# Hybrid decoder layer: the opening's first slab products at later w_ada chunks, and another home for the norm factor of tile 6

**Trace summary.** How to read it: one execution, slowest core, us unless ns; L and a number is a source line. 1 busy time by engine, 2 the same in 40 slices (tenths; PEclk the granted TensorE clock), 3 DMA queues, 4 the chain that set the end, 5 groups by cost and what they waited for, 6 DMA issues and landing times.

```text
span 666.6 us, 11627 instructions; the slowest of 8 cores (663.4 to 666.6 us)
## 1 busy us (share of the span) xinstructions
PE 535.3 (80%) x3752; PEld 267.9 (40%) x3752; DVE 476.8 (72%) x811; ACT 311.3 (47%) x694; POOL 53.4 (8%) x94
## 2 busy tenths in 40 slices
PE   1111115289999999999999999999998999999992
PEld 1111112144544447644455554544443444444440
DVE  1000000059999979999999899999999657848877
ACT  1111111128312148652999997999959226012211
POOL 2211112101000000000000000000021000000000
PEclk9999999569999989999999999999999999999996
DMA  8999999999934594334525987357549891171623
GB/s 134 182 182 181 183 185 185 183 251 219 170 67 88 85 143 91 65 64 79 112 44 96 157 151 128 64 96 121 102 69 156 156 314 65 74 242 63 231 85 126
DMA packets 19195, 89.84 MB, mean 135 GB/s; under 512 B 2208, under 2 KB 2368, under 8 KB 12352
## 3 DMA queue, kind: packets, MB, share of 16 engines
q0 software_dynamic: 13440, 75.54, 60.0%
q1 hardware_dynamic: 5696, 13.57, 6.3%
HBM read 139.06 MB, written 8.79 MB: 222 GB/s over the span
## 4 chain that ended last, share of the span: by engine, by line
PE 60%; DMA 21%; issue 7%; ACT 6%; DVE 5%; POOL 0%; DVEq 0%; ACTq 0%; POOLq 0%
PE psf L749 36%; PE psf L929 17%; DMA wb<-wada 14%; DMA wres<-wslabs 4%; DVE vT L1260 3%; DMA wb<-wslabs 2%; PE psf L795 2%; PE psf L861 1%; PE psf L849 1%; ACT P L1053 1%; PE psf L762 1%; ACT L1053 1%; PE psf L873 1%; ACT Pb L1063 1%; PE psf L901 1%
## 5 line engine op out<-in xcount | busy, mean ns | idle before, releaser
L749 PE MATMUL psf<-hT,wb 128*128 128x512 bf16 (+1 forms) x1344 | 263.8, 352 | 2.6 <-DMA wb<-wslabs 1.4
L1260 DVE SCALAR_TENSOR_TENSOR vT<-uT,cpk,vT 128x512 f32<-128x512 f32 x300 | 206.8, 747 | 3.2 <-ACT vT L1028 1.0
L749 PEld LDWEIGHTS psf<-hT,wb 128*128 128x128 bf16 x1344 | 115.0, 98 | 133.6 <-issue 7.6
L749 PE MATMUL psf<-chl,wb 128*128 128x2 bf16 x768 | 23.4, 164 | 97.0 <-DMA wb<-wada 97.0
L1165 DVE COPY mtmp<-psf 128x2 f32<-128x2 f32 x16 | 2.6, 160 | 120.4 <-PE psf L749 120.4
L964 ACT ACTIVATE hT<-xst,modT,s1T 128x544 bf16<-128x544 f32 (+1 forms) x32 | 26.8, 864 | 111.3 <-DVE s1T L1170 66.7
L749 PEld LDWEIGHTS psf<-chl,wb 128*128 128x128 bf16 x768 | 22.3, 101 | 102.1 <-issue 100.7
L929 PE MATMUL psf<-woutb,yTa 128*128 128x512 bf16 x256 | 61.1, 379 | 0.3 <-DVE sgcT L1321 0.3
L929 PE MATMUL psf<-woutb,sgcT 128*128 128x512 bf16 x256 | 61.1, 379 | 0.0
L1053 ACT ACTIVATE P<-psf,nm 128x161 f32<-128x161 f32 x128 | 48.8, 397 | 4.7 <-DVE nm L1268 4.1
L1063 ACT ACTIVATE Pb<-P,rden 128x160 bf16<-128x160 f32 x128 | 44.3, 424 | 1.0 <-PE psf L861 1.0
(11 more groups left out here) (145 smaller groups left out, 641.9 us busy)
## 6 DMA issues: line engine op xcount, KB each, us to landing
wb<-wada POOLq DMA_DIRECT2D x24, 1024.0 KB, 19.5
wb<-wslabs POOLq DMA_DIRECT2D x19, 1024.0 KB, 11.9
woutb<-wout POOLq DMA_DIRECT2D x16, 512.0 KB, 15.1
vT<-xs SPq DMA_DIRECT2D x7, 1024.0 KB, 10.6
out<-vT POOLq DMA_DIRECT2D x6, 1024.0 KB, 4.9
xst<-xT POOLq DMA_DIRECT2D x8, 608.0 KB, 33.4
xst<-xT POOLq DMA_DIRECT2D x8, 544.0 KB, 21.8
wres<-wslabs POOLq DMA_DIRECT2D x2, 1024.0 KB, 28.2
```

What stands on the lines that cost most here:

```text
L749: ins = e.matmul(out, lhsT=l, rhs=r, start=(i == 0), stop=(i == len(pairs) - 1))
L1260: e.scalar_tensor_tensor(out=acc[:, lo:lo + n], in0=ub[:, 2 + j + lo:2 + j + lo + n], scalar=cpk[:, C_CW + r * 31 + j:C_CW + r * 31 + j + ...
```

**Timings so far.**

| what | value |
|---|---|
| time, median of 3 runs | 671.01 us (670.36 to 671.14) |
| the profiled execution's own time | 668.16 us |
| its span, slowest core | 666.6 us (cores: 663.4 to 666.6) |
| mean granted clock of TensorE, by core | 0.968 to 0.973 |
| PE busy | 535.3 us (80%) |
| DVE busy | 476.8 us (72%) |
| ACT busy | 311.3 us (47%) |
| chain that ended last: PE / DMA / issue / ACT / DVE | 60% / 21% / 7% / 6% / 5% |

**Reference program.**

```python
c_act = jax.nn.silu(c)
mod = (c_act @ w_ada + b_ada)[:, None, :]          # 2048 -> 3 * 2048
shift, scale, gate = jnp.split(mod, 3, axis=-1)
h = x * (1.0 + scale) + shift
proj = h @ w_in                                     # 2048 -> 5632
q, k, v, g_attn, glu_a, glu_b, g_conv = jnp.split(proj, SPLIT_POINTS, axis=-1)
y_attn = banded_sink_attention(q, k, v, rel_bias, sinks) * silu(g_attn)
y_conv = conformer_conv(glu_a, glu_b, ...) * silu(g_conv)   # GLU, 31 taps, norm, silu, w_pw
y = jnp.concatenate([y_attn, y_conv], axis=-1) @ w_out
x = layer_norm(ALPHA * x + gate * y, ln_g, ln_b)
```

**Modification.** The first slab's products: 10 (blocks 0 to 4) after chunk 13, 18 (blocks 5 to 13) after chunk 14, then 2 after chunk 15 and 2 behind the loop; before, 22 after chunk 11 and then 2 each time. `FO` of tile 6 waits for the mean but not for `SQ`, and writes its result to the home of tile 0 (`xh`), once tile 0 has been stored; `FP` of tile 6 reads there and writes back to tile 6. The reciprocal of sd moves from `FO` to the first `FP`, in all tiles. Five numbers of the cost table behind `stage_order` change as well.

```diff
-              ... NMN=0.25, FO=2.5, FP=1.25,
+              ... NMN=0.25, FO=2.35, FP=1.3,
-TABLE_US, HOP, STEP, MB_US, X_US = 1.28, 0.35, 0.18, 3.1, 1.6
+TABLE_US, HOP, STEP, MB_US, X_US = 1.28, 0.35, 0.18, 3.1, 1.9
...
         if k == "FO":
-            return [("SQ", n), ("bc2",), ("TM", 15)]
+            return [("NMN" if n == 6 else "SQ", n), ("bc2",), ("TM", 15)]
         if k == "FP":
-            return [("FO", n // 2)]
+            return [("FO", n // 2), ("SQ", n // 2)]
...
-    ahead_us = dict(S=0.4, TP=0.4, PV=0.4, LS=0.4, PW=4.0, ...)
+    ahead_us = dict(S=0.4, TP=0.4, PV=0.4, LS=0.4, PW=1.0, ...)
...
-        fin[row] = clock[eng] + (2.0 if eng == "dma" else 6.0 if eng == "sp" else 0.0)
+        fin[row] = clock[eng] + (3.2 if eng == "dma" else 6.0 if eng == "sp" else 0.0)
...
-            def first_products(kc):
-                e.wait_ge(s_h, kc + 1)
-                for k, u in enumerate(FIRST):
-                    ins = e.matmul(psf[:, k * 512:(k + 1) * 512], lhsT=wg0[:, kc, k * 128:(k + 1) * 128],
-                                   rhs=hT[:, kc, col(0):col(0) + 512], start=(kc == 0), stop=(kc == KC - 1), skip_group_check=True)
-                    if kc == KC - 1:
-                        ins.then_inc(s_unit, 1)
+            def first_products(slab, blocks):
+                for kc in blocks:
+                    e.wait_ge(s_h, kc + 1)
+                    for k, u in enumerate(FIRST):
+                        if u[1] != slab:
+                            continue
+                        ins = e.matmul(psf[:, k * 512:(k + 1) * 512], lhsT=wres[slab][:, kc, (k % 2) * 128:(k % 2 + 1) * 128],
+                                       rhs=hT[:, kc, col(0):col(0) + 512], start=(kc == 0), stop=(kc == KC - 1),
+                                       skip_group_check=True)
+                        if kc == KC - 1:
+                            ins.then_inc(s_unit, 1)
...
-                if j == 11:
+                if j == 13:
                     e.wait_ge(d_res[0], 16)
                     e.wait_ge(s_ebv, 1)
-                    for kc in range(10):
-                        first_products(kc)
-                if j >= 11:
-                    first_products(j - 1)
+                    first_products(0, range(5))
+                if j == 14:
+                    first_products(0, range(5, 14))
+                if j >= 15:
+                    first_products(0, range(j - 1, j))
...
                 elif kind == "FO":
                     t8 = row[1]
                     i2 = t8 % 2
-                    e.wait_ge(s_sd4, t8 + 1)
-                    e.reciprocal(out=sd[:, i2:i2 + 1], in_=sd[:, i2:i2 + 1]).then_inc(s_og, 1)
                     e.wait_ge(s_nm, t8 + 1)
-                    e.wait_ge(s_sq, t8 + 1)
+                    if t8 == 6:
+                        e.wait_ge(d_out[0], 16)
+                    else:
+                        e.wait_ge(s_sq, t8 + 1)
...
-                    e.scalar_tensor_tensor(out=tile_at(t8, 0, D), in0=tile_at(t8, 0, D), scalar=nmean[:, i2:i2 + 1],
-                                           in1=rows(lng_bc, 0, D), op0=ALU.add, op1=ALU.mult).then_inc(s_og, 1)
+                    e.scalar_tensor_tensor(out=tile_at(0 if t8 == 6 else t8, 0, D), in0=tile_at(t8, 0, D),
+                                           scalar=nmean[:, i2:i2 + 1], in1=rows(lng_bc, 0, D), op0=ALU.add,
+                                           op1=ALU.mult).then_inc(s_og, 1)
                 elif kind == "FP":
                     t8, hf = row[1] // 2, row[1] % 2
                     i2, lo = t8 % 2, hf * 1024
+                    if hf == 0:
+                        e.wait_ge(s_sd4, t8 + 1)
+                        e.reciprocal(out=sd[:, i2:i2 + 1], in_=sd[:, i2:i2 + 1]).then_inc(s_og, 1)
+                        if t8 == 6:
+                            e.wait_ge(s_sq, 7)
                     e.wait_ge(s_og, 4 * t8 + 2)
-                    e.scalar_tensor_tensor(out=tile_at(t8, lo, 1024), in0=tile_at(t8, lo, 1024),
+                    e.scalar_tensor_tensor(out=tile_at(t8, lo, 1024), in0=tile_at(0 if t8 == 6 else t8, lo, 1024),
                                            scalar=sd[:, i2:i2 + 1], in1=rows(lnb_bc, lo, 1024), op0=ALU.mult,
                                            op1=ALU.add).then_inc(s_og, 1)
```

More of the change, by code:

```diff
@@ L81 @@
 DVE_US = dict(glu=0.6, gsa=0.18, gsb=0.17, MX=0.74, NM=0.14, DN=0.15, RD=0.1, Y=0.34, VA=0.6, VB=0.6,
-              TS=0.6, TM=0.6, W=0.75, mred=0.1, tap=1.2, half=0.65, EM=0.67, EA=1.25, NMN=0.25, FO=2.5, FP=1.25,
+              TS=0.6, TM=0.6, W=0.75, mred=0.1, tap=1.2, half=0.65, EM=0.67, EA=1.25, NMN=0.25, FO=2.35, FP=1.3,
               EC=0.65, NA=0.2, NB=0.4, NE=0.4, ND=0.8, LA=1.2, LB=1.4, LC=1.2, LD=0.65, LE=0.65)
-TABLE_US, HOP, STEP, MB_US, X_US = 1.28, 0.35, 0.18, 3.1, 1.6
+TABLE_US, HOP, STEP, MB_US, X_US = 1.28, 0.35, 0.18, 3.1, 1.9
 TABLE = dict(Gs="exp", Gb="exp", E1="exp", A="silu", C="silu", Z="silu", SD="ln", SQ="sqrt", SA="sqrt", SB="sqrt", SC="sqrt", RT="sqrt")
@@ L321, in stage_order @@
         dma=[[("slab", si) for si in range(NRES, len(SLABS))], [("wpw", 1), ("wpw", 0)], [("wout", kc) for kc in ahead]])
-    ahead_us = dict(S=0.4, TP=0.4, PV=0.4, LS=0.4, PW=4.0, PWk=4.0, conv=-0.6, VA=0.5, VB=0.5, FO=-0.6, FP=-0.6, MU=0.5)
+    ahead_us = dict(S=0.4, TP=0.4, PV=0.4, LS=0.4, PW=1.0, PWk=4.0, conv=-0.6, VA=0.5, VB=0.5, FO=-0.6, FP=-0.6, MU=0.5)
     while True:
```

**Forecast.** PE was taken to set the pace from 139.86 to 653.52 us, with weight transfers pacing before it and a DVE chain after. 671.0 - 0.8 (opening) - 1.15 (tail) = 669.0 us, range 666.9 to 671.3.

**After the run.** The edit hardly moved the run time (-0.28%).

| | before | after |
|---|---|---|
| time, median of 6 runs | 671.08 us | 668.46 us (667.56 to 669.34) |
| ratio of after to before | | 0.9972, 95% interval 0.9959 to 0.9986 |
| the profiled execution's own time | 668.16 us | 667.56 us |
| its span, slowest core (all cores) | 666.6 us (663.4 to 666.6) | 666.0 us (660.4 to 666.0) |
| mean granted clock, by core | 0.968 to 0.973 | 0.982 to 0.990 |

The kernel is faster by 0.28%, with an interval from 0.9 to 2.8 us. The two traced executions lie only 0.6 us apart, since the one of before was faster than all six timed runs of that kernel. So the two traces are compared stretch by stretch and over all eight cores, not by their spans.

What follows compares the result with a forecast made beforehand.

Steps and rivals of the forecast that it cites:

- The tail: End of the kernel, on DVE: FO of tile 6 starts about 3 us earlier and LA moves up; gain 1.15 us.
- The opening: Before BURST: 24 of 32 first products moved to chunks 13 and 14 may hold the clock; 2.0 us times 0.4, 0.8 us.
- would not be swallowed: At BURST: its last hT, written at 166.9 and used near 169.4, would let a 2.0 us earlier start count.
- The ordering costs: Attention and pointwise (PW) rows: changed cost numbers may shift them some tenths either way; 0, uncertainty 1 us.

**Why the prediction was right in its total, and where a step missed.**

Main cause of the shorter time: the tail. Writing the next-to-last tile's first norm factor (ln_g times x minus mean, `FO`) to another home lets it run ahead of the square root, so that nothing of that tile stands in front of the last tile's work or store. It shortens the way from the last output product to the end by 1.1 to 1.6 us (means of the cores: 13.31 us before and 11.83 after; 11.98, 11.70 and 11.72 us with the tail alone, with the change traced a second time and with the change without its opening; 13.09 and 13.28 us with the opening alone and with the costs alone). The kernel that keeps the tail and the new costs but has the old opening took 665.47 us beside 666.92, ratio 0.9975 (0.9962 to 0.9989), at least as fast as the whole change on that chip (665.70 us, 0.9983). With the tail alone the slowest core's time moved by no more than its noise (667.48 us beside 667.56, ratio 0.999, 0.9974 to 1.0007), but the mean span of all eight cores fell by 0.9 us (0.4 to 1.5).

**The total.** 669.0 us was forecast, faster by over 0.2% as the likeliest case; 668.46 us came, ratio 0.9972 (0.9959 to 0.9986). Timed again, the change gave 0.9983 (0.997 to 0.9996). Both intervals hold the tail's 0.2%. What the first comparison shows above it, some 0.5 us of 1.9 by the ratio, no run reproduces, and it is not explained by any part. That the total came so near is partly luck: of the forecast 1.95 us, 0.8 were for an opening that gave nothing, and the tail gave a little more than its 1.15.

**The tail, 1.15 us: right in mechanism, with one size too large and a store left out.** The forecast was that `FO` of tile 6 starts about 3 us earlier, fills DVE's gaps, and takes the second `FP` (times 1/sd, plus ln_b) out from between the last tile's mean and its `LA` (times ln_g). It did: `FO` followed the mean by 0.4 us in place of 3.4, and the stretch from the last product to the last DVE operation fell from 9.46 to 8.65 us. That is 0.81 and not 1.15 us: with `FP` gone the 1.19 us it took came off, but the last tile's second residual piece began 0.46 us after the start of the operation ahead of it, where it was 0.11 us before; the profile names no wait ("issue"). Core 6, before and then after:

```profile
654.61 0.15 DVE L1399 TENSOR_SCALAR l_ep<-l_e 128x1 f32<-128x1 f32 x1
654.72 0.69 DVE L1385 SCALAR_TENSOR_TENSOR vT<-vT,tg_sb 128x512 f32<-128x512 f32 x1
```

```profile
655.40 0.15 DVE L1411 TENSOR_SCALAR l_ep<-l_e 128x1 f32<-128x1 f32 x1
655.86 0.69 DVE L1397 SCALAR_TENSOR_TENSOR vT<-vT,tg_sb 128x512 f32<-128x512 f32 x1 [0.30 <-issue]
```

Left out of the sum was the store. Before, tile 6's 1 MB was handed over at 658.23, two microseconds ahead of the last tile's stores at 660.34; after, at 651.89. These are the POOL rows of the two timelines, core 6, before and then after:

```profile
658.23 0.71 POOL L729 DMA_DIRECT2D out<-vT  x1 [17.07 <-DVE vT L1374]
```

```profile
651.89 0.71 POOL L729 DMA_DIRECT2D out<-vT  x1 [9.67 <-DVE vT L1386]
```

With that store out of the way, the last tile's first store (512 KB) landed in 2.8 us in place of 3.9, as the DMA view of the last microseconds shows, before and then after:

```profile
out<-vT SPq DMA_DIRECT2D x1, 512.0 KB, 3.9
out<-vT SPq DMA_DIRECT2D x2, 256.0 KB, 2.9
```

```profile
out<-vT SPq DMA_DIRECT2D x1, 512.0 KB, 2.8
out<-vT SPq DMA_DIRECT2D x2, 256.0 KB, 2.6
```

From the last DVE operation to the end it went from 3.85 to 3.18 us (3.63 and 3.83 with the opening alone and the costs alone; 3.31, 2.96, 3.04 and 3.06 in the four other kernels that have the tail). No run moved the store alone: its share is read from the traces, not shown by an experiment. Nor was it tried what causes the 0.46 us.

**The opening, 0.8 us (2.0 us at a chance of 0.4): this step missed.** The forecast weighed whether the full clock lasts from the moved products to 140 us, and named an idle time of one to three microseconds before chunk 15 as the danger "on some core". The clock fell again on all eight, behind waits for chunk 15 of 2.8 to 4.7 us; on core 6 the moved products had begun at 125.28 and ended at 129.32, not at 127.0 and near 131 to 133. Even where that wait was 0.70 us, on one core of the change timed again, the clock fell, as shorter waits for `hT` and the slab followed. Summed over 112 to 148 us, the time for which the profile shows half clock went from 28.2 to 9.0 us (mean of the cores, from windows of 1 us). The true saving is smaller, as the first moved products ran at the half-clock pace under a shown 1.00 (last section), and nearly all of it lay where PE only waits for transfers. The Trainium skill, TensorE: Matmul & The Clock Gate, section "HAM oscillation — how this bites in real kernels", describes this pattern, a wait for a transfer after which the next work starts at half clock; the trace agrees, with 4.39 us of waiting for chunk 15 and a granted clock of 0.50 from about 133.9 to 144.0. The stretch from the second resident slab's first product to `BURST` (the products of the second half of `hT`) fell by 0.61 us in the first pair of traces, but by 0.06 us between the change without its opening and the whole change (16.64 to 16.58). `BURST` did not begin reliably earlier: at 156.36 us beside 156.52 in the first pair, and at 153.87 beside 153.28 for the whole change and the change without its opening. In the time nothing is left: with the opening moved alone the kernel took 668.01 us beside 667.56 (ratio 1.0002), and with it alone undone 665.47 beside 665.70. With the waits filled by unused products the clock stayed at 1.00 and the stretch was 14.61 us on every core, 2.3 us less than before, so 2.0 us was about the right size of what a held clock gives in that stretch; what the runs don't bear out is the chance of 0.4 that the moved products alone hold it: the clock fell again on all 24 traced cores of the three runs that have them without unused products.

**That 2.0 us "would not be swallowed": not contradicted, and not fully tested.** `BURST` did not wait for `hT`: it took 13.97 us on all cores before and after, and on cores 0 to 3 with the clock held too. (On cores 4 to 7 of the chip of that run it took 14.3 to 15.7 us in every kernel, the old opening included.) With the clock held, the stretch was 2.3 us shorter, but the added products delayed its start by 0.9 to 1.3 us, so that `BURST` began only 0.5 to 1.4 us earlier than in the other kernels of that chip; about 0.8 us of it is in the time. A later wait for a slab, up to 1.7 us near 237 us, could take a part; no run separates it.

**The ordering costs, 0 with 1 us of uncertainty: right in size, wrong in place.** The forecast feared moved rows of attention and of the pointwise products. PE's and the transfers' order is in fact the same row for row; 57 DVE rows, mostly taps of the convolution, and 2 ACT rows changed places, and with the costs alone the kernel took 667.57 us beside 667.56 (ratio 0.9998, 0.9984 to 1.0012).

**What to carry to other kernels.**

At the end of a kernel, look at what of the tile before the last still stands between the last tile's operations, and at whether its store is still under way when the last stores start: by the traces they were worth 0.8 and about 0.6 us here, and both came from one result written to a buffer that was free. Moving work to keep the clock up pays only if the clock is still up at the work that needs it; here waits of 2.8 to 4.7 us and then shorter ones lay between. A stretch that became shorter is a gain only if it doesn't start later by as much: compare when the next stage begins, too.

**What the runs showed of the hardware.**

On 18 of 64 traced cores the granted clock fell to 0.50 for three to four microseconds near 238 us, and on those alone the next 32 products took 8.3 to 8.7 us in place of 6.8 to 7.6 (from the start of the first to the start of what follows; the duration in a row is a little longer). All 18 had just waited 0.81 to 1.67 us for a slab, behind 32 products of 2 columns and a few small ones; no core that waited less fell, and ten that waited as long (0.82 to 1.49 us) didn't. Two cores of the kernel after show it, core 2 and core 1:

```profile
236.65 0.45 PE L854 MATMUL psf<-kT,qT 64*128 64x160 bf16 x4
238.09 8.75 PE L749 MATMUL psf<-hT,wb 128*128 128x512 bf16 x32 [1.00 <-DMA wb<-wslabs]
```

```profile
236.56 0.45 PE L854 MATMUL psf<-kT,qT 64*128 64x160 bf16 x4
236.94 7.08 PE L749 MATMUL psf<-hT,wb 128*128 128x512 bf16 x32
```

Windows of core 2 there, with the clock in the third column from the right:

```profile
237.00:238.00 1.00, 0.10 (x2) 0.00 (x0) 1.00 (x2) 0.00 (x0) 0.49 (x1) 1.00 1.14 131
238.00:239.00 1.00, 0.91 (x3) 0.38 (x4) 1.00 (x3) 0.00 (x0) 0.00 (x0) 0.72 0.66 115
239.00:240.00 1.00, 1.00 (x4) 0.43 (x3) 1.00 (x3) 0.79 (x1) 0.00 (x0) 0.50 1.06 172
```

It happened on one core of eight before and on three after; the 32 products took 7.16 us before and 7.62 after (means), 0.46 of the 0.79 us by which the middle of the kernel looked longer; with two, two and two of eight in the costs alone, the change again and the opening undone, no kernel stands out. A second such place lies near 510 us: ahead of 32 products of the pointwise layer PE waited 2.65 us for ACT on each of the 32 cores of the kernel before, the kernel after, the change again and the opening undone, and the clock fell for 3.4 us on 14 of them (3, 4, 3 and 4). The same wait thus costs the clock on some cores and not on others; what decides it, no run here shows.

The granted clock is shown as 1.00 from the start of the span on, before any fall; but the first products after the long thin opening were slow: 9 recorded in 3.91 us (0.43 us each) at a shown 1.00 in 118:124, and 17 in 4.04 us (0.24 us each) in 124:130. So up to the first fall the pace of the products, not the clock column, tells the level here: 0.43 us is the 1.2 GHz one. The Trainium skill, TensorE: Matmul & The Clock Gate, section "Wait — 56ns, not 53.3ns?", gives 426.7 ns for 512 columns at the lower level; the rows agree.
